# A decoder block on eight cores: plain fp32 products instead of split weights, column-half projections, pooling of x, and 21 row buffers

**Profiler page.** The page is one execution under the profiler, slowest core; times in us unless marked ns, Lnnn a source line. Parts: engine busy times, 40 slices in busy tenths (PEclk is TensorE's granted clock), DMA queues, the critical chain, the costliest instruction groups (busy, mean ns, idle before and its releaser), DMA issues.

```text
span 326.0 us, 2492 instructions; the slowest of 8 cores (318.2 to 326.0 us)
## 1 busy us (share of the span) xinstructions
PE 201.0 (62%) x789; PEld 107.9 (33%) x789; DVE 212.9 (65%) x471; ACT 91.7 (28%) x151; POOL 123.2 (38%) x98
## 2 busy tenths in 40 slices
PE   5979799599758800588483264506555744564654
PEld 4967577489656500154221011001101100110111
DVE  0679947834873899949986984698544545545552
ACT  3456455976422842010511200121000000000021
POOL 1767010000750699355065225314533452231820
PEclk9799999989957955599788569557855576556557
DMA  5898998999980599579969999999999999999980
GB/s 112 168 312 245 141 375 314 288 246 331 339 354 0 167 298 331 238 252 325 375 224 330 328 330 347 345 340 318 356 343 346 348 314 346 341 346 338 316 307 32
DMA packets 17884, 93.75 MB, mean 288 GB/s; under 512 B 2256, under 2 KB 3024, under 8 KB 8272
## 3 DMA queue, kind: packets, MB, share of 16 engines
q0 software_dynamic: 9792, 67.11, 60.4%
q1 hardware_dynamic: 7936, 26.36, 27.4%
q10 hardware_dynamic: 144, 0.13, 0.1%
HBM read 93.34 MB, written 0.26 MB: 287 GB/s over the span
## 4 chain that ended last, share of the span: by engine, by line
DMA 37%; PE 25%; DVE 24%; ACT 6%; issue 4%; SPq 2%; POOL 2%; POOLq 0%; DVEq 0%; ACTq 0%
DMA rows<-experts,idx 23%; PE ps L833 11%; DMA w_raw<-w_units 11%; DVE rows L1029 5%; PE ps L603 4%; PE ps L604 3%; DMA rows<-experts,half_idx 3%; DVE o2g L943 2%; DVE w_lo L868 2%; ACT w_hi L460 2%; DVE diag L1044 2%; DVE cand L972 1%; POOL rows L438 1%; SPq L338 1%; PE ps L797 1%
## 5 line engine op out<-in xcount | busy, mean ns | idle before, releaser
L833 PE MATMUL ps<-rows,diag 128*64 128x512 f32 x256 | 94.2, 882 | 98.7 <-DVE diag L1044 95.1
L1029 DVE CUSTOM_DVE_ANT_0 rows<-rows,hf 128x1024 f32<-128x1024 f32 x64 | 81.6, 1290 | 45.2 <-DMA rows<-experts,idx 44.5
L430 POOL DMA_INDIRECT rows<-experts,idx x60 | 68.0, 1134 | 113.3 <-PE ps L833 93.8
L833 PEld LDWEIGHTS ps<-rows,diag 128*64 128x64 f32 x256 | 21.4, 183 | 169.6 <-DVE diag L1044 138.6
L583 ACT ACTIVATE a_gelu<-a_dot,stat 128x2 f32<-128x2 f32 (+1 forms) x34 | 10.0, 295 | 142.9 <-DVE a_dot L1029 142.9
L408 POOL TENSOR_TENSOR w_lo<-w_raw,w_hi 128x2048 fp32r<-128x2048 f32 x3 | 15.2, 5093 | 37.0 <-ACT w_hi L460 37.0
L1044 DVE TENSOR_SCALAR diag<-fold,a_gelu,gates 128x64 f32<-128x64 f32 x64 | 17.9, 346 | 17.1 <-ACT a_gelu L583 15.1
L855 DVE TENSOR_TENSOR w_lo<-w_raw,w_hi 128x2048 fp32r<-128x2048 f32 x8 | 18.3, 2286 | 11.0 <-ACT w_hi L460 11.0
L868 DVE TENSOR_TENSOR w_lo<-w_raw,w_hi 128x512 fp32r<-128x512 f32 x24 | 21.0, 905 | 3.1 <-ACT w_hi L450 3.1
L460 ACT ACTIVATE w_hi<-w_raw 128x2048 fp32r<-128x2048 f32 x11 | 20.8, 1910 | 5.7 <-DMA w_raw<-w_units 5.7
L450 ACT ACTIVATE w_hi<-w_raw 128x512 fp32r<-128x512 f32 x24 | 14.1, 627 | 16.8 <-DMA w_raw<-w_units 16.6
(11 more groups left out here) (173 smaller groups left out, 313.1 us busy)
## 6 DMA issues: line engine op xcount, KB each, us to landing
w_raw<-w_units SPq DMA_DIRECT2D x11, 1024.0 KB, 9.2
w_raw<-w_units SPq DMA_DIRECT2D x24, 256.0 KB, 10.3
w_late<-w_units SPq DMA_DIRECT2D x3, 1024.0 KB, 12.3
x_sb<-xT SPq DMA_DIRECT2D x3, 384.0 KB, 12.4
skT<-sub_keysT SPq DMA_DIRECT2D x1, 1024.0 KB, 12.5
rows<-experts,idx POOLq DMA_INDIRECT x60, 16.0
att_sb<-att_consts SPq DMA_DIRECT2D x1, 640.0 KB, 9.7
res<-x_res SPq DMA_DIRECT2D x1, 512.0 KB, 12.8
```

The source lines that it names most:

```text
L430: pool.indirect_dma_start(rows[:, j % BUFS], None, experts, bass.IndirectOffsetOnAxis(ap=idx[:, j // TOPK, j % TOPK:j % TOPK + 1], axis=0) ...
L833: last = pe.matmul(ps[c * OWN:(c + 1) * OWN, 0], diag[:, g % DIAGS, i], rows[:, j % BUFS, D + c * W:D + (c + 1) * W], start=False, stop=j ...
L1029: dve.tensor_tensor_reduce(u, u, hf[:], 1.0, 0.0, ALU.mult, ALU.add, a_dot[:, j:j + 1]).then_inc(dots_done, 1)
```

**Timings so far.**

| what | value |
|---|---|
| time, median of 3 runs | 330.61 us (329.62 to 332.1) |
| span of the profiled execution, slowest core (5) | 326.0 us |
| spans of the 8 cores | 318.2 to 326.0 us |
| busy: TensorE (PE) | 201.0 us, 62% |
| busy: VectorE (DVE) | 212.9 us, 65% |
| busy: ScalarE (ACT) | 91.7 us, 28% |
| busy: GpSimd (POOL) | 123.2 us, 38% |
| moved by DMA | 93.75 MB, 288 GB/s over the span |

**Task.**

```
h = rmsnorm(x, norm_mix);  z = h @ w_in            # q | k | v | p, 512 columns each
att = dilated_attention(q, k, v)                    # 3 dilated causal windows, mixed by their softmax sums
pooled[g] = mean over the last (2,4,8,16)[g] tokens of p[g], minus p[g]
x = x + concat(att, (pooled[g] @ w_pool[g]) * pool_scale) @ w_out
hf = rmsnorm(x, norm_ffn)
q = hf @ w_query                                    # 8 heads x 2 halves x 128
sc = q . sub_keys                                   # 128 scores per half; top 16 of each, top 16 of the 256 sums
x = x + sum over picks of gelu(expert_u[e] . hf) * gate * expert_v[e]
out = rmsnorm(x, norm_final)
```

**Patch.**

- `w_raw`, `w_hi`, `w_lo`, the rounding on ACT and the subtractions on DVE and POOL go. Each weight has a place of its own in SBUF, and TensorE multiplies fp32 by fp32, one matmul per step.
- Products with 64 tokens (`q`, output projection, routing queries) run through `halves`: channels k go to the lower 64 columns of the array, channels k+1 to the upper 64, and the two partial sums are added later by `fold`, as the high and low parts were.
- The window means are taken by DVE on normalised x (`xn`, `s2`, `s4`, `s8`, `xp`) before the projection, so the projection of the pooling part needs 64 tokens of each group instead of 192 of all. `pool_scale` is applied when the result leaves PSUM.
- DVE, not POOL, makes the squares of x. DVE, not ACT, copies the transposed softmax.
- SP loads nearly everything without waits; the output weights wait for `k_done` and `q_done`, routing weights 2 and 3 for `s_done` and `xp_done`. x and the key weights come as contiguous blocks, most of them in pairs of steps.
- `BUFS` goes from 8 to 21. Rows 11 and 12 wait for `x2_set`, rows 13 to 20 for the products that read `w_query`, which lies under them.

```diff
-U_K, U_Q, U_V, U_P, U_OUT, U_QUERY = 0, 2, 4, 6, 8, 12
-UNITS = U_QUERY + 2 * SLOTS
-RAW = 3
-RING = 5
-PIECED = 6
-LATE = range(U_QUERY + RAW, U_QUERY + 2 * RAW)
-LATE_BUF = 4
-BUFS = 8
+PIECES = ((0, 1), (1, 2), (2, 4), (4, 6), (6, 8))
+SPAN = 2 * OWN + WINDOWS[-1] - 2
+SPAN_AT = FRAME - SPAN
+BUFS = 21
...
-            def load_piece(k):
-                if k >= RAW * KU:
-                    sp.wait_ge(piece_lo_done, k - RAW * KU + 1)
-                sp.dma_start(piece(w_raw, k), w_units[k // KU, :, k % KU]).then_inc(piece_in[k], 16)
-            def load_w(u):
-                if u in LATE:
-                    sp.wait_ge(o_done, PAIRS)
-                elif u >= RAW:
-                    sp.wait_ge(*cut_of(ring_step(u) - RAW))
-                sp.dma_start(raw(u), w_units[u]).then_inc(raw_of(u)[0], 16)
             sp.dma_start(vec_sb[:], vecs).then_inc(vec_in, 16)
-            for k in range(KD):
-                load_piece(k)
-                if k < 2 or k % 2 == 0:
-                    last = k + 1 if k < 2 else k + 2
-                    sp.dma_start(x_sb[:, k:last], xT[:, k:last]).then_inc(x_in[x_part(k)], 16)
-            for u in range(U_Q, UNITS):
-                if u < PIECED:
...
-                else:
-                    load_w(u)
-                if u == U_Q + 1:
-                    sp.dma_start(ident[:], consts[:, 0:P]).then_inc(const_in, 16)
...
+            for n, (a, b) in enumerate(PIECES):
+                x_from, k_from = (x_one[a], k_one[a]) if n < 2 else (x_two[n - 2], k_two[n - 2])
+                sp.dma_start(x_sb[:, a:b], x_from).then_inc(x_in[n], 16)
+                sp.dma_start(w_k[:, a:b], k_from).then_inc(k_in[n], 16)
+            for h in range(2):
+                sp.dma_start(w_q[:, h * KU:(h + 1) * KU], w_units[h]).then_inc(q_in[h], 16)
+            sp.dma_start(con_sb[:], consts).then_inc(const_in, 16)
+            for h in range(2):
+                sp.dma_start(w_v[:, h * KU:(h + 1) * KU], w_units[2 + h]).then_inc(v_in[h], 16)
+            sp.dma_start(att_sb[:], att_consts).then_inc(att_in, 16)
+            for h in range(2):
+                sp.dma_start(w_p[:, h * KU:(h + 1) * KU], w_units[4 + h]).then_inc(p_in[h], 16)
+            sp.dma_start(wpl[:], w_pool).then_inc(pool_w_in, 16)
+            for c in range(2):
+                sp.wait_ge(*((k_done, 1) if c == 0 else (q_done, 1)))
+                for h in range(2):
+                    sp.dma_start(w_o[:, c, h * KU:(h + 1) * KU], w_units[6 + 2 * c + h]).then_inc(o_in[2 * c + h], 16)
+            sp.dma_start(res[0:OWN], x_res).then_inc(res_in, 16)
+            sp.dma_start(hf[:], gains[0:1].broadcast_to([P, D])).then_inc(g_ffn_in, 16)
+            sp.dma_start(skT[:], sub_keysT).then_inc(keys_in, 16)
+            for n in range(SLOTS):
+                if n == 2:
+                    sp.wait_ge(s_done, PAIRS)
+                    sp.wait_ge(xp_done, 1)
+                for h in range(2):
+                    sp.dma_start(w_query[:, n, h * KU:(h + 1) * KU], w_units[10 + 2 * n + h]).then_inc(query_in[2 * n + h], 16)
...
-            for k in range(KD):
-                pool.wait_ge(x_in[x_part(k)], 16)
-                pool.tensor_tensor(sq[:, k], x_sb[:, k], x_sb[:, k], ALU.mult).then_inc(sq_done, 1)
-                if k:
-                    pool.wait_ge(sq_done, k + 1)
-                    if k > 1:
-                        pool.wait_ge(sq_added, k - 1)
-                    pool.tensor_tensor(sq_sum[:], sq_sum[:] if k > 1 else sq[:, 0], sq[:, k], ALU.add).then_inc(sq_added, 1)
...
-            pool.tensor_copy(z_hl[:, :, 0:OWN], x_hi[:, :, z_cols].bitcast(F32)).then_inc(z_hl_done, 1)
-            pool.tensor_copy(z_hl[:, :, OWN:], x_lo[:, :, z_cols].bitcast(F32)).then_inc(z_hl_done, 1)
-            pool.wait_ge(pool_w_in, 16)
-            pool.wait_ge(scale_in, 16)
-            pool.tensor_tensor(wpl[:], wpl[:], wpl_scale[:], ALU.mult).then_inc(wpl_done, 1)
-            def cut_lo(u):
-                pool.wait_ge(w_hi_done, u - PIECED + 1)
-                pool.tensor_tensor(w_lo[:, u % RING], raw(u), w_hi[:, u % RING].bitcast(F32),
-                                   ALU.subtract).then_inc(pool_lo_done, 1)
...
-                if j in CUTS_BEFORE:
-                    cut_lo(CUTS_BEFORE[j])
-                if LATE_BUF <= j < LATE_BUF + len(LATE):
-                    pool.wait_ge(*cut_of(LATE[j - LATE_BUF]))
-                if j == BUFS - 1:
+                if j == 11:
                     pool.wait_ge(x2_set, 1)
+                if 13 <= j < BUFS and j % 2:
+                    pool.wait_ge(query_done, (j - 13) // 2 + 1)
                 if j >= BUFS:
...
-            def cut_hi(u):
-                act.wait_ge(*raw_of(u))
-                if u >= RING:
-                    act.wait_ge(w_used, u - RING + 1)
-                act.activation(w_hi[:, u % RING], raw(u), ACT.Copy).then_inc(w_hi_done, 1)
...
+                act.wait_ge(x_in[piece_of(k)], 16)
+                act.activation(xg[:, k], x_sb[:, k], ACT.Copy, scale=vec_sb[:, k:k + 1]).then_inc(xg_done, 1)
...
-            transposed_out(0)
-            transposed_out(1)
-            cut_hi(10)
-            transposed_out(2)
-            transposed_out(3)
-            cut_hi(11)
...
+            act.wait_ge(z_done, 1)
+            act.activation(zps[:], ps[:, Z_BANK:Z_BANK + 2, 0:P], ACT.Copy).then_inc(zps_done, 1)
+            act.wait_ge(o_done, 2)
+            for h in range(2):
+                b = HD * h
+                act.activation(mix[b:b + HD, 0:2], pairs_out(0, h), ACT.Copy).then_inc(o_out, 1)
...
-            cut_hi(16)
-            cut_hi(17)
...
+            def halves(bank, cols, tokens_of, weights_of, k, first, last):
+                for h in range(2):
+                    done = pe.matmul(ps[h * OWN:(h + 1) * OWN, bank, cols], tokens_of(k + h), weights_of(k + h),
+                                     start=first, stop=last)
+                return done
             def keys(k):
-                wh, wl = piece(w_hi, k), piece(w_lo, k)
-                passes = [(wh, x_hi, x_hi_done), (wh, x_lo, x_lo_done), (wl, x_hi, piece_lo_done)]
-                pe.wait_ge(piece_hi_done, k + 1)
-                for i, (w, m, ready) in enumerate(passes):
-                    pe.wait_ge(ready, k + 1)
-                    for c in range(PAIRS):
-                        last = pe.matmul(ps[:, c, 0:FRAME], w[:, c * P:(c + 1) * P], m[:, k],
-                                         start=k == 0 and i == 0, stop=k == KD - 1 and i == 2)
+                pe.wait_ge(k_in[piece_of(k)], 16)
+                pe.wait_ge(xg_done, k + 1)
+                for c in range(PAIRS):
+                    done = pe.matmul(ps[:, c, 0:FRAME], w_k[:, k, c * P:(c + 1) * P], xg[:, k],
+                                     start=k == 0, stop=k == KD - 1)
+                if k == KD - 1:
+                    done.then_inc(k_done, 1)
+            for k in range(6):
                 keys(k)
...
+            for k in range(0, KD, 2):
+                pe.wait_ge(q_in[k // KU], 16)
+                done = halves(Q_BANK, slice(0, W), lambda k: xg[:, k, own_cols], lambda k: w_q[:, k], k, k == 0, k == KD - 2)
+            done.then_inc(q_done, 1)
...
-                    pe.matmul(out_c, x_hi[:, k, toks], wh, start=k == 0, stop=False)
-                    pe.matmul(out_c, x_hi[:, k, toks], wl, start=False, stop=False)
-                    last = pe.matmul(out_c, x_lo[:, k, toks], wh, start=False, stop=k == KD - 1)
+                    done = pe.matmul(ps[:, V_BANK[c]], xg[:, k, c * P:(c + 1) * P], w_v[:, k], start=k == 0, stop=k == KD - 1)
...
-                wh, wl = w_hi[:, u % RING, k % KU], w_lo[:, u % RING, k % KU]
-                out_z, toks = ps[:, Z_BANK[0]], slice(FRAME - P, FRAME)
-                pe.matmul(out_z, x_hi[:, k, toks], wh, start=k == 0, stop=False)
-                pe.matmul(out_z, x_hi[:, k, toks], wl, start=False, stop=False)
-                pe.matmul(out_z, x_lo[:, k, toks], wh, start=False, stop=k == KD - 1)
-                last = two(ps[:, Z_BANK[1]], z_hl[:, k], u, k % KU, k == 0, k == KD - 1)
+                pe.wait_ge(p_in[k // KU], 16)
+                for g in range(4):
+                    h = g % 2
+                    done = pe.matmul(ps[h * OWN:(h + 1) * OWN, Z_BANK + g // 2, 0:P], xp[:, k, g], w_p[:, k, g * P:(g + 1) * P],
+                                     start=k == 0, stop=k == KD - 1)
+                if k == KD - 1:
+                    done.then_inc(z_done, 1)
...
-            def mixed(n, half, c):
-                u = U_OUT + n
-                pe.wait_ge(*cut_of(u))
-                for part, bank, a, b in MIX_PARTS:
-                    if part == c:
-                        for k4 in range(KU):
-                            last = two(ps[:, bank, a:b], mix_hl[:, half * KU + k4], u, k4, half == 0 and k4 == 0,
-                                       half == 1 and k4 == KU - 1, slice(a, b))
```

(36 more changed lines are left out.)

490 lines of the change are left out of this document (174 added, 316 removed).

**Forecast.** Transfers were taken to bound it, with 39 us of DMA idle, some 26 winnable. Terms 90 + 1 - 0.5 + 198 + 9.5 gave a 298 us span, and with 4.6 more 302.6 us; range 295 to 317.

**After the run.** The kernel now needs 9.4% less time.

The changed kernel takes 299.9 us (median of 5 executions, three of them from 298.85 to 299.9) against 330.61 us: a ratio of 0.9057 with a 95% interval of 0.9014 to 0.91. In some executions the chip runs one die slower and adds some 14 us; all ratios and comparisons here leave those out, so that for a few experiments only one or two times remain, and a ratio is missing. The span of the profiled execution is 297.1 us on its slowest core (0), 28.9 us less than before.

What follows compares the result with a forecast made beforehand.

Steps and rivals of the forecast that it cites:

- rows begin: End of the front: 90 us for transfers and TensorE, 1 more for meeting, 0.5 less for rows beginning under the last weights.
- row stage: Row gathers: 67.11 MB at 339 GB/s take 198 us; with 21 buffers 12.8 us of idle go and none comes.
- from span to time: Whole kernel: 4.6 us added to the span of 298, the earlier median 330.61 less the profiled span 326.0.
- Transfers of the front: DMA before the first row: 89 us of work due, 4.8 us idle at the start, ending at 90.
- my term of 2: Front transfers: runs of 4 and 8 KB replacing 2 KB ones in 5 MB of pieces save nothing to 4 us, 2 taken.
- The tie at 90: Before the first gather: transfers and TensorE both end at about 90 and delay each other, adding 1 us.
- TensorE's chain: Front, keys to routing queries: first gather at 88.3 us, 81 to 93 by the low and high unit prices.
- Softmax wait and `o2g`: Front: TensorE's 3.33 us softmax wait should go, and `o2g` costs 0.42 us per 256 columns with POOL idle.
- Rate of rows: Row stage: rows move at 339 GB/s; the skill page's 358 GB/s would give 187 us, not borne out by the trace.
- Pairs that don't overlap: Rival 1, TensorE's front: pairs do not overlap or the clock falls; 20 us more, 320, half of it 310; chance 0.17.
- the dozen at 0.28: TensorE's front, under rival 1: a dozen tiling changes at 0.28 us each would be 3.4 us, a time of 306.
- Rows starved: Rival 2, row stage: something other than buffers paces rows, such as picks on DVE; 12.8 us stay, 315; chance 0.10.

Runs made afterwards that it cites:

- The old layout: Changed kernel reading x and key weights from the arrays laid out as before, same order and sizes of transfers: 302.97 and 303.47 us.
- one half: Changed kernel with both products of each pair in `halves` on the lower 64 columns, the upper half getting one product with zeros: 315.93 us.
- fewer bytes: Changed kernel without the load of the last group's routing weights (2.1 MB), set to a constant by GpSimd instead: 303.42 us.
- core 0 with leftovers: Core 0 of the changed kernel, 21 buffers, with GpSimd's 128 x 2048 subtractions ahead of gathers 5, 6 and 8: span 298.8 us, no time given.
- set A: Changed kernel with 8 buffers, 14 buffers, one half or the old layout, on another chip beside the kernel before, which took 332.01 us there.
- the attempts at the tail: Changed kernel with seven unread products in TensorE's waits, 298.58 to 299.7 us; or with two halved rows instead of four, 299.42 to 300.79 us.

**Why the prediction was right, and where it missed.**

Predicted 302.6 us, range 295 to 317, faster with 0.94. Measured 299.9. The sum by its terms: rows begin at 90.5, measured 84.8 (5.7 less); row stage 198, measured 201.6 (3.6 more); tail 9.5, measured 10.7 (1.2 more); from span to time 4.6, measured 2.8 (1.8 less). Together that is 2.7 us less than predicted. It is a small miss made of larger ones that cancel, and that is luck.

- **Transfers of the front: mis-sized.** Predicted to end at 90, with 4.8 us idle at the start and 4 us less to move; they ended at about 83. SP's queue had 11.2 us less work, not 4. The idle time of the first 16 us was 2.9. The old layout takes 27.0% of 301.2 us, 81.3, where the three other kernels of its set take 79.8 to 80.2: 1 to 1.5 us, so my term of 2 for it was about right. The bytes were 2 more. The other 7 to 8 us are shown by the rows (279 and 301 GB/s before, 332 and 334 after) but not explained: q1 has 5280 packets instead of 7936, and rounding and subtractions beside the transfers are gone. I did not separate these.
- **The tie at 90: wrong.** TensorE's chain alone set the first gather, as the runs with one half and with fewer bytes show. The 1 us for a tie did not exist.
- **TensorE's chain: right, with a start too late.** Keys ended at 29.3 (31), attention queries at 33.4 (35), values at 57.5 (60), the pooling part at 66.8 (69.3), and the first gather was at 84.8 (88.3, range 81 to 93). I had the keys start at 8.09, as in the earlier trace rows; without the rounding of x they started at 5.88, and the 2.2 us stay in the chain. Unit prices, with two records to a product: 512 columns 13.04 / 15 = 0.87 (0.90), a pair in `halves` 3.66 / 4 = 0.92 (0.97), all pooling products 2 x 1.97 = 3.9 (4.8).
- **Softmax wait and `o2g`: right.** The wait of 3.33 us is gone, `o2g` takes 0.69 and 0.43 us, and moving two subtractions in the kernel before does the same there.
- **Row stage: the size was nearly right, the reason wrong.** "With 21 buffers ... 12.8 us of idle go" named the wrong edit. Eight buffers are enough to keep the DMA engines at 0.99, and some 5 us of idle time return when the subtractions do. The buffers' own gain is not shown to be anything. Nor did all of it go: from the first gather on some 5.5 us are still idle, of 13. My own reading of the earlier trace rows had a clue beside it, DVE busy with leftovers of the splitting, but I took the longest wait for the costly one, followed the chain to the buffer and not on to its cause, and did not look at how long DVE's operations took: the dot product of 5.51 us stands in that trace. The 3.6 us more of the row stage are mostly its beginning: the second gather follows 2.64 us after the first, and the share is 0.68 from 84.8 to 92, so 2.3 us are idle; and up to 130 us rows come at 327 GB/s, not 339.
- **Rate of rows: right from 130 us on.** 338 and 339 GB/s by 339 predicted, 327 before that. The estimate from the Trainium skill's page DMA: Bandwidth & Descriptors (Specifications), 358 GB/s, which would have saved 10 us, is not reached in any stretch of the table.
- **From span to time: mis-sized.** The 4.6 us set the median of some runs against the span of another. The time of an execution is 1.75 to 2.9 us above its own slowest core, mostly 1.8 (298.85 and 297.1; 332.49 and 330.7). The rest of the 4.6, some 2.8 us, must be that the profiled execution before was faster than the median, as its own time is not on record: 326.0 and 1.8 give an estimate of 327.8, below all the times that are. After, that difference was 1.05.
- **Rivals.** Pairs that don't overlap were priced at 320; the experiment that makes them so gives 315.9, so the price was about right and the rival did not happen. The changes between tilings do cost something, though little, and I overlooked it in the row that I read as nothing. Where the shape of the array changes, the next product begins 0.07 us ahead of the modelled end of the last (29.76 and 29.83, 33.35 and 33.42, 58.27 and 58.35; the earlier trace rows: 151.93 and 152.01). Where it stays it begins 0.16 ahead (57.53 and 57.69). All ten changes without a wait ahead of the first gather show 0.07 or 0.08, so a change costs 0.09 us by this estimate, and the ten some 0.9 us, not the 3.4 of the dozen at 0.28. Rows starved only in the first 7 us. The clock was 1.00 until 92 us.

**What to carry to other kernels.**

When an engine waits for a buffer, first ask whether the transfers stood idle meanwhile: a wait of 12.26 us cost nothing here, one of 4.37 us cost four. Then follow the chain on: who frees it, and is that engine doing each of its operations in its usual time? Look for the same operation and shape at two durations (0.42 and 4.27 us, 1.22 and 5.51 us), and at what GpSimd does in the longer one; moving elementwise work of two SBUF operands from GpSimd to VectorE gave 2% by itself. Compare a time with the span of its own execution before using the difference as a term, and a rate with one from the same chip.

**What I had not expected of the hardware.**

- GpSimd's subtraction of 128 x 2048 (4.5 to 5.3 us) holds up even an integer operation of VectorE on 8 columns: 2.77 us, where the next one takes 0.16.
- Contiguous blocks in HBM for the first pieces raise the rate of the first 16 us from 171 GB/s to between 231 and 235, while the busy share of the DMA engines rises only from 0.79 to between 0.85 and 0.88.
- Between 92 and 130 us the changed kernel moves 327 GB/s at a share of 0.98, and core 0 with leftovers 310 at 1.00: the share alone doesn't tell the rate.
- A change between the full array and its column halves delays the next fp32 product by some 0.09 us (it begins 0.07 instead of 0.16 us ahead of the last one's modelled end).
- The rate of rows differs from set to set, and so perhaps from chip to chip: with 21 buffers, from 130 to 196 us, the eight cores move 328 to 336 GB/s in set A and 336 to 340 in the changed kernel's own runs and with the attempts at the tail.
